# Norm of the heads' outputs in a decoder block: sums over partitions on GpSimd in place of TensorE, the norm applied one head later

## The diff under test

For heads 0 to 6 the two products with ones are taken out. VectorE writes the sum of the squares (o squared plus the term that carries eps) to `norm`; GpSimd sums `norm` over partitions in place by one `partition_all_reduce`, issued in the next head's pass between its work on `decay` and its work on X. ScalarE takes Ln and Exp of the whole `norm` in the next head, after Silu(z); GpSimd multiplies the output by it after X; the gain `onorm_g` goes as a scale into the split into `o_hi` (ScalarE) and `o_lo` (VectorE), and the stores follow there. Where VectorE multiplied by gain, norm and Silu(z), it now multiplies by Silu(z) alone. The eighth head keeps its products. The loads of the seven stored heads and the products of the merge projection that use them are put in another order, with head 6 last; the first pass of the loop is written out.

```diff
@@ GpSimd, one head
+            def head_pool(h, first):
                 pool.wait_ge(crow_in, 16 * h + 32)
                 pool.tensor_tensor(decay[:], decay[:], neg_mask[:, None, :].to_broadcast([P, TT, P]), ALU.add)\
                     .then_inc(decay_log, 1)
                 pool.wait_ge(decay_log, 3 * h + 1)
                 pool.tensor_tensor(decay[:], decay[:], ncum[:, :, bass.ds(h, 1)].to_broadcast([P, TT, P]), ALU.add)\
                     .then_inc(decay_log, 1)
+                if not first:
+                    pool.wait_ge(squared, past(3 * h))
+                    pool.sem_inc(waits_passed, 1)
+                    pool.partition_all_reduce(norm[:], norm[:], P, bass.bass_isa.ReduceOp.add)\
+                        .then_inc(dims_summed, 1)
                 pool.wait_ge(base_moved, moved(h, 160))
                 for t in range(TT):
                     last_spread = pool.tensor_tensor(X[:, t]..., inv_rows..., sub_mask..., ALU.mult)
                 last_spread.then_inc(decay_log, 1)
+                if not first:
+                    pool.wait_ge(root_done, past(2 * h))
+                    pool.wait_ge(o_step, past(2 * h - 1))
+                    pool.tensor_tensor(o_raw[:], o_raw[:], norm[:], ALU.mult).then_inc(o_step, 1)
@@ SyncE: store of o_lo moved to the end of a head's pass; loads for the merge
-            sp.wait_ge(head_out, past(48 * (H - 1)))
             for k in range(H - 1):
+                if k == 0:
+                    sp.wait_ge(head_out, past(48 * (H - 1) - 32))
+                if k == H - 2:
+                    store_o_lo(H - 1)
+                    sp.wait_ge(head_out, past(48 * (H - 1)))
@@ ScalarE, one head
                 for half in range(2):
                     evac(None, half, z_act[:, half * HALF:(half + 1) * HALF], ACT.Silu, group("head", h, 1, half))
+                if not first:
+                    act.wait_ge(dims_summed, h)
+                    act.activation(norm[:], norm[:], ACT.Ln, bias=eps_o_col[:], scale=1.0 / P).then_inc(root_done, 1)
+                    act.wait_ge(root_done, past(2 * h - 1))
+                    act.activation(norm[:], norm[:], ACT.Exp, scale=-0.5).then_inc(root_done, 1)
                 act.wait_ge(v_conv, 8 * h + 8)
                 act.activation(vv[:], vv[:], ACT.Silu).then_inc(silu_done, 1)
...
                     evac(None, half, gate_a[:, half * HALF:(half + 1) * HALF], ACT.Copy, group("head", h, 2, half))
+                    if half == 0 and not first:
+                        act.wait_ge(o_step, past(2 * h))
+                        act.activation(o_hi[:], o_raw[:], ACT.Copy, scale=params[:, 12 * KD:12 * KD + 1])\
+                           .then_inc(o_hi_done, 1)
+                        act.wait_ge(o_hi_done, 2 * h - 1)
+                        act.dma_start(o_hi_d[bass.ds(h * P - P, P), :], o_hi[:].bitcast(F32)).then_inc(head_out, 16)
...
-                for half in range(2):
-                    act.wait_ge(norm_mm, past(2 * h + half + 1))
-                    act.activation(norm[:, half * HALF:(half + 1) * HALF], ps[:, 2 + half], ACT.Ln,
-                                   bias=eps_o_col[:], scale=1.0 / P).then_inc(root_done, 1)
                 key_norms(h + 1)
-                act.wait_ge(root_done, past(2 * h + 2))
-                act.activation(norm[:], norm[:], ACT.Exp, scale=-0.5).then_inc(inv_root, 1)
                 key_roots(h + 1)
                 evac_conv("head", h, 4, 1, 0)
                 split_w_hi(act, "head", h + 1, 1)
-                act.wait_ge(o_step, past(2 * h + 2))
-                act.activation(o_hi[:], o_raw[:], ACT.Copy).then_inc(o_hi_done, 1)
...
@@ VectorE, one head
+                if not first:
+                    dve.wait_ge(o_hi_done, 2 * h - 1)
+                    dve.scalar_tensor_tensor(out=o_lo[:], in0=o_raw[:], scalar=params[:, 12 * KD:12 * KD + 1],
+                                             in1=o_hi[:], op0=ALU.mult, op1=ALU.subtract).then_inc(o_hi_done, 1)
                 for t in range(TT):    # the recurrence
...
-                dve.tensor_tensor(LX[:], LX[:], kk_decay[:], ALU.add).then_inc(squared, 1)
+                dve.tensor_tensor(norm[:], LX[:].rearrange("p t i -> p (t i)"),
+                                  kk_decay[:].rearrange("p t i -> p (t i)"), ALU.add).then_inc(squared, 1)
...
-                dve.wait_ge(inv_root, h + 1)
                 dve.wait_ge(o_copied, past(TT * h + TT))
-                dve.scalar_tensor_tensor(out=o_raw[:], in0=o_raw[:], scalar=params[:, 12 * KD:12 * KD + 1],
-                                         in1=norm[:], op0=ALU.mult, op1=ALU.mult).then_inc(o_step, 1)
-                dve.wait_ge(o_step, past(2 * h + 1))
+                dve.wait_ge(squared, past(3 * h + 2))
                 dve.tensor_tensor(o_raw[:], o_raw[:], z_act[:], ALU.mult).then_inc(o_step, 1)
                 key_scales(h + 1)
...
-                dve.wait_ge(o_hi_done, 2 * h + 1)
-                dve.wait_ge(o_step, past(2 * h + 2))
-                dve.tensor_tensor(o_lo[:], o_raw[:], o_hi[:], ALU.subtract).then_inc(o_hi_done, 1)
@@ TensorE
-            def square_sums(h, bank):
-                pe.wait_ge(o_copied, past(TT * h + TT))
-                pe.wait_ge(squared, past(3 * h + 3))
-                for half in range(2):
-                    cols = slice(half * HALF, (half + 1) * HALF)
-                    pe.matmul(ps[:, bank + half], ones[:], o_squares[:, cols], start=True, stop=True)\
-                      .then_inc(norm_mm, 1)
...
                 tile_half("head", h, 4, head_tile(h, 4), 0)
-                square_sums(h, 2)
                 key_products(h + 1)
                 tile_half("head", h, 4, head_tile(h, 4), 1)
```

More of the change, by code:

```diff
@@ L503, in decoder_block @@
         squared = sem("squared")
-        norm_mm = sem("norm_mm")
+        dims_summed = sem("dims_summed")
         root_done = sem("root_done")
-        inv_root = sem("inv_root")
         k_root = sem("k_root")
@@ L532, in decoder_block @@
         head_out = sem("head_out")
-        o_in = [sem(f"o_in{n}") for n in range(2)]
+        o_in = [sem(f"o_in{n}") for n in range(3)]
         last_summed = sem("last_summed")
@@ L599, in decoder_block @@
         block = ctx.enter_context(nc.Block())
-        ahead = [x_turned, norm_mm, squared, o_step, m_step, wo_lo_done, out_mm, x1_done, mb_done,
+        ahead = [x_turned, squared, o_step, m_step, wo_lo_done, out_mm, x1_done, mb_done,
                  q_dec_done, head_out, logits_done, h_hi_done, h_lo_done, mb_out, o_copied, x1_turned,
@@ L863, in _ @@
             pool.wait_ge(masks_done, N_MASKS + 5)
-            with pool.Fori(0, H) as h:
+            def head_pool(h, first):
                 pool.wait_ge(crow_in, 16 * h + 32)
@@ L878, in _ @@
                 last_spread.then_inc(decay_log, 1)
+                if not first:
+                    pool.wait_ge(root_done, past(2 * h))
+                    pool.wait_ge(o_step, past(2 * h - 1))
+                    pool.tensor_tensor(o_raw[:], o_raw[:], norm[:], ALU.mult).then_inc(o_step, 1)
+            head_pool(0, True)
+            with pool.Fori(1, H) as h:
+                head_pool(h, False)
             pool.wait_ge(m_lo_done, 2 + KD)
@@ L1124, in head_sp @@
                 inverse_rows(h)
-                if not first:
-                    store_o_lo(h)
                 cross_rows(h)
@@ L1135, in head_sp @@
                 load_crow(h + 1)
+                if not first:
+                    store_o_lo(h)
             head_sp(0, True)
@@ L1142, in _ @@
             inverse_rows(H - 1)
-            store_o_lo(H - 1)
             cross_rows(H - 1)
@@ L1147, in _ @@
             sp.wait_ge(proj_done, group("head", H - 1, 2, 1))
-            sp.wait_ge(head_out, past(48 * (H - 1)))
             for k in range(H - 1):
+                if k == 0:
[3 more added lines that the diff above has]
+                    sp.wait_ge(head_out, past(48 * (H - 1)))
                 for dst, src in ((so_hi, o_hi_d), (so_lo, o_lo_d)):
-                    sp.dma_start(dst[:, k].bitcast(F32), src[k * P:(k + 1) * P, :]).then_inc(o_in[k // 4], 16)
+                    sp.dma_start(dst[:, k].bitcast(F32), src[k * P:(k + 1) * P, :]).then_inc(o_in[k // 3], 16)
             def load_mt(n, first=0, end=LAST):
@@ L1506, in last_norm @@
                 act.wait_ge(bank_free, 2 + 2 * head_tile(h, 2) + 2)
+                act.wait_ge(head_out, past(48 * h))
                 act.dma_start(gate_a_d[bass.ds(h * P, P), :], gate_a[:]).then_inc(head_out, 16)
@@ L1509, in last_norm @@
                     cols = slice(half * HALF, (half + 1) * HALF)
-                    act.wait_ge(norm_mm, past(2 * h + half + 1))
+                    act.wait_ge(dims_summed, h + half + 1)
                     act.activation(norm[:, cols], ps[:, 6 + half], ACT.Ln, bias=eps_o_col[:], scale=1.0 / P)\
@@ L1515, in last_norm @@
                     act.wait_ge(root_done, past(2 * h + half + 1))
```

(45 more changed lines are left out.)

## What the kernel has to compute

```python
def hybrid_mixer(h, w_in, ...):
    qkv, z, b_lg, a_lg, s_b, s_c, s_x, g_a, g_b = split_cols(h @ w_in)
    qkv = jax.nn.silu(causal_depthwise_conv(qkv, conv_qkv_w))
    ...
    o = gated_delta_rule_chunked(q, k, v, g, beta)          # (1, 1024, 8 heads, 128)
    o = o * lax.rsqrt(jnp.mean(o * o, axis=-1, keepdims=True) + EPS) * onorm_g
    o = o * jax.nn.silu(z.reshape(bsz, t_len, N_HEADS, HEAD_DV))
    y_a = o.reshape(bsz, t_len, VAL_DIM) @ w_proj_a
    ...
```

## Where the time went without the edit

| | before |
|---|---|
| time, median of 3 runs | 1977.56 us (1976.2 to 1979.18) |
| span of the profiled execution | 1977.9 us |
| TensorE products, busy | 1908.4 us (96%) |
| VectorE, busy | 1473.9 us (75%) |
| ScalarE, busy | 982.2 us (50%) |
| GpSimd, busy | 314.5 us (16%) |
| chain that ended last | TensorE 70%, VectorE 13%, DMA 6%, ScalarE 5% |

### Its profile

One profiled execution on the slowest core, in us unless ns is written; L12 is line 12 of the kernel. 1 busy time (PEld: TensorE's weight loads), 2 busy tenths in 40 slices (PEclk: granted clock), 3 DMA queues, 4 the chain that ended last, 5 costly groups with the idle time before them and its releaser, 6 DMA issues.

```text
span 1977.9 us, 28478 instructions
## 1 busy us (share of the span) xinstructions
PE 1908.4 (96%) x9519; PEld 1584.6 (80%) x9519; DVE 1473.9 (75%) x1966; ACT 982.2 (50%) x1354; POOL 314.5 (16%) x243
## 2 busy tenths in 40 slices
PE   5999999999999999999999899998999999999996
PEld 5778888778888888888888787876888888888883
DVE  6966676676756858658577455677999999999996
ACT  5343223301453544535535343125888788788863
POOL 0332323001102101021011000001222222222210
PEclk7999999999999999999999999998999999999998
DMA  8133223687132222222232678437999999999966
GB/s 301 32 82 103 68 80 106 213 294 248 40 106 72 70 75 77 80 70 71 84 93 59 206 266 262 140 143 280 372 383 383 382 380 381 386 387 383 400 252 257
DMA packets 225500, 398.93 MB, mean 202 GB/s; under 512 B 50805, under 2 KB 163878, under 8 KB 199974
## 3 DMA queue, kind: packets, MB, share of 16 engines
q1 hardware_dynamic: 205254, 342.28, 49.8%
q10 hardware_dynamic: 10976, 39.15, 5.1%
q0 software_dynamic: 9216, 16.80, 2.2%
HBM read 356.89 MB, written 58.06 MB: 210 GB/s over the span
## 4 chain that ended last, share of the span: by engine, by line
PE 70%; DVE 13%; DMA 6%; ACT 5%; issue 5%; SPq 1%; ACTq 0%; DVEq 0%; POOL 0%; POOLq 0%
PE ps L3152 17%; PE ps L2756 13%; PE ps L769 12%; PE ps L3196 9%; PE ps L3047 4%; PE ps L2786 3%; PE ps L3138 1%; DVE vv L2019 1%; DMA inv_rows<-inv_d 1%; DMA so_lo<-o_lo_d 1%; DMA inv_d<-sub_x 1%; PE ps L2950 1%; PE ps L2980 1%; PE ps L3176 1%; PE ps L2994 1%
## 5 line engine op out<-in xcount | busy, mean ns | idle before, releaser
L637 DVE TENSOR_TENSOR mw_lo<-mw_raw,mw_hi 128x2048 fp32r<-128x2048 f32 x192 | 436.9, 2290 | 44.0 <-ACT mw_hi L632 43.8
L632 ACT ACTIVATE mw_hi<-mw_raw 128x2048 fp32r<-128x2048 f32 x192 | 368.1, 1919 | 116.2 <-PE ps L3152 67.0
L769 PE MATMUL ps<-h_hi,w_lo 128*128 128x512 f32 x704 | 287.9, 409 | 3.0 <-ACT mod_rows L1447 1.3
L769 PE MATMUL ps<-h_hi,w_hi 128*128 128x512 f32 x704 | 275.5, 391 | 0.0
L769 PE MATMUL ps<-h_lo,w_hi 128*128 128x512 f32 x704 | 274.9, 391 | 0.0
L3152 PE MATMUL ps<-mw_hi,xT_lo 128*128 128x512 f32 x512 | 203.9, 398 | 3.1 <-DVE xT_lo L2525 2.3
L3152 PE MATMUL ps<-mw_hi,xT_hi 128*128 128x512 f32 x512 | 201.1, 393 | 0.0
L3152 PE MATMUL ps<-mw_lo,xT_hi 128*128 128x512 f32 x512 | 200.3, 391 | 0.0
L769 PEld LDWEIGHTS ps<-h_hi,w_hi 128*128 128x128 f32 x704 | 132.6, 188 | 28.4
L769 PEld LDWEIGHTS ps<-h_hi,w_lo 128*128 128x128 f32 x704 | 133.0, 189 | 26.6 <-ACT conv_in L1454 1.8
L769 PEld LDWEIGHTS ps<-h_lo,w_hi 128*128 128x128 f32 x704 | 133.2, 189 | 22.3
(11 more groups left out here) (436 smaller groups left out, 4042.4 us busy)
## 6 DMA issues: line engine op xcount, KB each, us to landing
mw_raw<-in_w_dram SPq DMA_DIRECT2D x192, 1024.0 KB, 8.2
w_raw<-in_w_in_dram SPq DMA_DIRECT2D x44, 512.0 KB, 5.0
ada_h<-in_w_ada_dram SPq DMA_DIRECT2D x32, 512.0 KB, 6.0
pair_w<-in_w_in_dram SPq DMA_DIRECT2D x28, 512.0 KB, 4.8
y_t<-y_d SPq DMA_DIRECT2D x7, 1024.0 KB, 10.1
ada_sc<-in_w_ada_dram SPq DMA_DIRECT2D x4, 1024.0 KB, 8.7
s_d<-sc_acc ACTq DMA_DIRECT2D x8, 512.0 KB, 5.5
gate_b_d<-gate_sig ACTq DMA_DIRECT2D x8, 512.0 KB, 5.0
```

What stands on the lines that cost most here:

```text
L632: act.activation(mw_hi[off % NSPLIT][:], mw_raw[off % NRAW][:], ACT.Copy).then_inc(mw_hi_done, 1)
L637: dve.tensor_tensor(mw_lo[off % NSPLIT][:], mw_raw[off % NRAW][:], mw_hi[off % NSPLIT][:], ALU.subtract).then_inc(mw_lo_done, 1)
L769: last = pe.matmul(dst, lhs[:, s, k], rhs[:, k, cols], start=(k == 0 and part == 0), stop=(k == KD - 1 and part == 2))
```

## On the chip

Run time went up by 0.88%.

The changed kernel takes 1994.68 us (median of 6 runs, 1990.14 to 1999.94) against 1977.84 us before (6 runs, 1976.2 to 1979.88): ratio 1.0088, 95% interval 1.0073 to 1.0102. It is 16.8 us slower, where 12 us less were forecast.

The account below looks back on a forecast made before the run. TensorE was taken to bound the kernel where the change acts; dropping two products with ones saves 7 x 1.71 = 12.0 us, all else fitting idle time: 1977.6 - 12.0 = 1965.6 us, range 1962 to 1980.

Parts of the forecast that it names:

- TensorE's part: End of each head on TensorE: two products with ones hold the full engine 1.71 us; seven heads lose them, 12.0 us.
- the sum fits the gap: GpSimd's sum over partitions, estimated at 17 us, fits the about 26 us between its input being ready and X.
- ScalarE's work fits its own: Ln, Exp and three table loads, about 6 us, fit ScalarE's 9.19 us idle before the Silu of v.
- The open term: GpSimd's sum over partitions, shown by no row: seven halving passes, estimated at 17 us, in about 26 us before X.
- The rival foreseen: GpSimd's instruction takes say 40 us; X and TensorE come 14 us late in seven heads: about 2064 us; slower: chance 0.22.
- follows X: GpSimd's product of the head's output with the norm, about 2 us, comes after X; no cost was added for it.
- the chain beside TensorE: VectorE loses the norm wait (0.64 us idle) and multiplication (1.28 us); the chain comes some 2 to 3 us earlier.
- The condition that the prediction named: TensorE's 12.0 us gain over seven heads is kept only if the chain beside TensorE also gets shorter.

## Looking back

### Why the prediction was wrong

**Main cause, shown.** GpSimd multiplies the head's output by the norm (2.66 us) just while VectorE does the taps (multiply-and-add steps) of v's convolution, which read two tiles in SBUF; three of them then take 4.34 us in place of 2.33 us. TensorE, which had hardly any idle time there (0.9 us in seven heads), waits 15.2 us in seven heads for the chain behind the taps, 2.35 us in one pass, and then runs for some 3 us at 1.2 GHz in place of 2.4. With that product on 8 of 1024 columns a head took 78.67 us in place of 82.67 (79.90 before the change); with the product whole but after the taps, the kernel took 1969.5 us against 1979.3 us before, where the change as made took 1994.7.

**Right: TensorE's part.** The two products with ones were priced at 1.71 us a head, 12.0 us in all, all of it on the path. With both GpSimd instructions cut to 8 columns, and all else of the change in place, the heads took 12.6 us less than before (569.5 against 582.1 us). That the two figures are so close is partly luck: one head in the loop gained 2.23 us and not 1.71, of which 0.22 us was less idle time of TensorE, and the last pass lost 0.8 us.

**Right: the sum fits the gap, and ScalarE's work fits its own.** The open term was the length of the sum over partitions, put at 17 us in a gap of 26 us. It took 6.13 us, so the estimate was nearly three times too long; it also began only 6.0 us after its input was written, which the prediction did not foresee and which the gap held too. The rival foreseen, an instruction that outlasts the gap and makes X late, did not happen: X waited 16.08 us for its DMA, and not for the sum. With the change, ScalarE still stood idle for 5.56 us before the Silu of v. Ln, Exp and the table loads were all present in the run with both GpSimd instructions cut to 8 columns, where TensorE was busy for 465.59 of 466.00 us.

**Wrong: the product with the norm counted as free, because it "follows X" on an idle engine.** This is the step that failed. The prediction asked whether GpSimd had the time, and not what VectorE did in that time. The term, put at nothing, is 4.0 us a head, by the run with that product on 8 columns: 1.84 us in which TensorE is idle and 2.16 us more for its instructions (the same 2702 in six heads), while its granted clock over the six heads goes from 1.00 to 0.97. So the lower clock about doubled the price of the lateness. The trace before the change already had a sign of it. GpSimd's eight instructions for X are alike and take 0.46 us in the median; one that began 0.25 us after a VectorE product of two SBUF tiles took 2.16 us, and ended 0.33 us behind it (no run tested this pair by itself):

```profile
765.75 2.08 DVE L2094 TENSOR_TENSOR pair_prod<-pair_half,pair_first 128x1024 f32<-128x1024 f32 x1
766.00 2.16 POOL L874 TENSOR_TENSOR X<-inv_rows,sub_mask 128x128 f32<-128x128 f32 x1
L874 POOL TENSOR_TENSOR X<-inv_rows,sub_mask x64: 442/463/2177, 522.4 to 1088.7; 128x128 f32<-128x128 f32 x64
```

**Wrong: the chain beside TensorE as getting 2 to 3 us shorter.** The multiplication by the norm did leave it, but the product with Silu(z) that stayed runs beside the sum and takes 2.75 us in place of 1.22. So from the start of VectorE's sum of squares to the taps on v the chain took 37.11 us in place of 38.34, only 1.2 us less, and behind the three long taps, at the transposes of Y, it was 0.79 us longer than before (44.13 against 43.34 us). TensorE, without the products with ones, came to the products with Y 1.56 us earlier (44.52 us behind the same start, and 46.08 before); the two make the wait of 2.35 us. The condition that the prediction named, that the gain is kept only if this chain gets shorter too, was right, and it was not met. With the sum cut to 8 columns the product with Silu(z) took 1.21 us and a head 2.30 us less. The two costs do not add: both cut short give 5.00 us, not 4.00 + 2.30, since with both cut TensorE is already full (0.41 us idle in six heads) and nothing more can be gained.

The Trainium skill has this rule, on its page "SBUF — State Buffer", section "Who interferes with whom": a VectorE instruction with two SBUF inputs contends with a GpSimd instruction that reads SBUF, one with at most one SBUF input (outside the two-port modes) does not. The traces agree: the taps and the product with Silu(z) were held up; with the product by the norm moved behind the taps, the transposes (1.29 us) and the products that read PSUM (2.12 us) beside it were not. The page also says that the one that loses blocks fully, for the whole of the other's instruction. For the product by the norm this fits: the second tap of v began at about 775.2 us, 0.4 us after GpSimd's product, and ended at about 778.0 us, 0.6 us behind that product's end at 777.4 us. For the sum it does not fit the record, since VectorE went on some 1.7 us before the sum's recorded end.

### What to carry to other kernels

Before work goes to an idle GpSimd, look up what VectorE does in the same microseconds: here instructions with two SBUF inputs were held up beside a long GpSimd instruction, and those that read PSUM or one tile were not. Such a hold shows as a longer duration and not as a wait, so look for one form of instruction whose longest record is far above its median. The same work a few microseconds later can turn the sign of a change; one more wait, for the end of VectorE's taps, was worth 25 us here (1969.5 against 1994.7 us). And where TensorE is full, a wait of 2 us can be dearer than 2 us, here 4.0 us a head for 1.84 us of idle time: look at the granted clock just behind it.

### What was not expected of the hardware

- A sum over 128 partitions of 128x1024 float32 values, spread back to all partitions, took 6.13 us on GpSimd, and 0.43 us for 128x8. In both cases it began about 6 us after its input was ready (in one pass `norm` was written by 738.50 us and the sum began at 744.52 us, and the trace names no releaser). In that time VectorE's three taps on q, with two SBUF inputs, kept their 2.33 us, so in this time nothing is held up. What fills it stays open.
- In the same pass the record of the sum ends at 750.65 us, yet the product with Silu(z), of 1.22 us when alone, ended at 750.13 us; so VectorE was let on at about 748.9 us, before the record's end. In all seven passes that product ended 5.61 or 5.62 us behind the sum's start, though it began 2.67 to 2.96 us behind it; so VectorE was let on some 4.4 us behind the sum's start each time. From when on it is held can't be told from the trace.
- An idle time of TensorE of only 2.35 us was followed by a fall of its clock from 2.4 to 1.2 GHz (mean 0.57 from 786.3 to 789.7 us). Such a fall came behind six of the seven waits, the seventh having been 0.63 us. With the sum on 8 columns the waits of the first six passes were 1.45 to 1.78 us, and behind three of them the clock fell (means of 0.52 to 0.56 over 3.4 us) while behind the other three it stayed at 1.00. With idle times of about 0.4 us a head, as with the product on 8 columns, it was 1.00 over six heads.
